# Decoder block: order of the FFN's up pairs and down units in phases of eight and four, weight splits three rounds later

### What does this kernel compute?

```python
h2 = rmsnorm(x, g_ffn[l])
up = causal_depthwise_conv(jnp.einsum('bsd,df->bsf', h2, w_up[l]), w_conv[l], b_conv[l])
gate, val = jnp.split(up, 2, axis=-1)
x = x + jnp.einsum('bsf,fd->bsd', jax.nn.silu(gate) * val, w_down[l])
...
return rmsnorm(x, g_final)
```

### What does the change do?

The order of the FFN becomes: eight up pairs, four down units, then three times four pairs and four units, then two pairs and six units. It was: seven pairs, then two units and two pairs in turn, six units at the end. A down unit i is split in round i + 3 instead of round i (on ScalarE it was a round earlier), with the last units made up in the last two rounds: round 20 splits 17, 18 and 19, round 21 splits 20 and 21. Rings and slots keep their sizes.

```diff
--- before.py
+++ after.py
@@ -72,18 +72,16 @@
 U_AB = U_G + 2 * KD
 U_O = U_AB + KD
 U_F = U_O + KD
-DOWN_LAG = 7
+FFN_UPS = (8, 4, 4, 4, 2)
+FFN_DOWNS = (2, 2, 2, 2, 3)
 
 
 def ffn_order():
 
-    order = [("up", p) for p in range(DOWN_LAG)]
-    up = DOWN_LAG
-    for j in range(NF // 2):
-        order.append(("down", j))
-        for _ in range(min(2, NF - up)):
-            order.append(("up", up))
-            up += 1
+    order, up, down = [], 0, 0
+    for ups, downs in zip(FFN_UPS, FFN_DOWNS):
+        order += [("up", up + i) for i in range(ups)] + [("down", down + j) for j in range(downs)]
+        up, down = up + ups, down + downs
     return order
 
 
@@ -96,6 +94,7 @@
 RAW = 8
 SPLIT = [U_PV + i for i in range(KA)] + [DOWN[i] for i in range(NF)]
 SPLIT_AT = {u: i for i, u in enumerate(SPLIT)}
+SPLIT_LAG = 3
 WARMUP = 12
 WARMUP2 = 6
 RING = 5
@@ -370,6 +369,10 @@
 
             return ps[:, slot(job), 0:2 * TOK].rearrange("p (b n) -> p b n", b=2)
 
+        def split_after(p):
+
+            return max(p + 1 - SPLIT_LAG, 0) if p < NF - 2 else p
+
         def up_of(p):
 
             return ups[:, p % 2, :, :] if p < UNSCALED else pair_of(f"p{p}")
@@ -572,14 +575,13 @@
                 act.activation(f_hi[:, p % NF_BUF, :], conv[:, p % NC_BUF, 0, :], ACT.Copy).then_inc(s_fhi, 1)
 
 
-            hi(KA, KA + 1)
             for p in range(NF):
                 taps2(p)
                 if p:
                     hidden_hi(p - 1)
-                if p + 1 < NF:
-                    hi(KA + p + 1, KA + p + 2)
+                hi(KA + split_after(p - 1), KA + split_after(p))
                 silu(p)
+            hi(KA + split_after(NF - 1), KA + NF)
             hidden_hi(NF - 1)
 
 
@@ -841,11 +843,14 @@
                     up_out(p)
                 if p:
                     hidden(p - 1)
-                lo(KA + p, KA + p + 1)
+                if p < NF - 1:
+                    lo(KA + split_after(p - 1), KA + split_after(p))
                 if p:
                     hidden_lo(p - 1)
                 taps(p)
+            lo(KA + split_after(NF - 2), KA + split_after(NF - 1))
             hidden(NF - 1)
+            lo(KA + split_after(NF - 1), KA + NF)
             hidden_lo(NF - 1)
```

### What did one profiled run look like?

How to read it: one execution, slowest core, us unless ns; L and a number is a source line. 1 busy time by engine, 2 the same in 40 slices (tenths; PEclk the granted TensorE clock), 3 DMA queues, 4 the chain that set the end, 5 groups by cost and what they waited for, 6 DMA issues and landing times.

```text
span 240.0 us, 4221 instructions; the slowest of 8 cores (235.0 to 240.0 us)
## 1 busy us (share of the span) xinstructions
PE 227.6 (95%) x1708; PEld 213.3 (89%) x1708; DVE 111.3 (46%) x285; ACT 80.7 (34%) x178; POOL 4.4 (2%) x14
## 2 busy tenths in 40 slices
PE   8899999999999999999999999999699979999990
PEld 8789987999997999999999998999599979999970
DVE  0284550259930113324328474371637083782853
ACT  2240610633523110001027436070733065572642
POOL 1001010100000000000010000000000000000000
PEclk9769999999999999999999999999989999999998
DMA  6999999999986579899976988898947879760002
GB/s 129 223 378 325 329 292 336 347 337 335 332 277 264 180 249 307 279 284 300 360 279 244 288 302 288 279 341 270 298 160 329 284 313 296 281 231 0 0 1 87
DMA packets 9609, 62.61 MB, mean 261 GB/s; under 512 B 1224, under 2 KB 1517, under 8 KB 2422
## 3 DMA queue, kind: packets, MB, share of 16 engines
q1 hardware_dynamic: 9292, 62.07, 77.4%
q10 hardware_dynamic: 298, 0.27, 0.4%
HBM read 61.81 MB, written 0.54 MB: 260 GB/s over the span
## 4 chain that ended last, share of the span: by engine, by line
PE 78%; DMA 12%; DVE 5%; issue 2%; ACT 1%; SPq 0%; ACTq 0%; DVEq 0%
PE ps L899 59%; DMA raw<-in_weights 9%; DMA brow<-in_bucket_rows 3%; PE aux L881 2%; PE aux L883 2%; PE aux L882 2%; DVE w_lo L605 2%; DVE conv L814 2%; PE ps L882 2%; PE ps L881 2%; PE ps L883 2%; PE aux L931 1%; PE aux L977 1%; PE aux L996 1%; PE aux L986 1%
## 5 line engine op out<-in xcount | busy, mean ns | idle before, releaser
L899 PEld LDWEIGHTS ps<-h2r,raw 128*128 128x128 f32 x576 | 67.7, 194 | 5.6 <-DVE conv L814 5.0
L899 PE MATMUL ps<-h2r,raw 128*128 128x130 f32 x576 | 68.6, 279 | 4.2 <-DVE conv L814 4.2
L899 PE MATMUL ps<-h,raw 128*128 128x130 f32 (+1 forms) x544 | 68.5, 286 | 0.0
L899 PEld LDWEIGHTS ps<-h,raw 128*128 128x128 f32 x544 | 65.3, 193 | 2.0 <-issue 0.6
L454 ACT ACTIVATE w_hi<-raw 128x1024 fp32r<-128x1024 f32 x26 | 27.1, 1052 | 48.6 <-DMA raw<-in_weights 41.2
L605 DVE TENSOR_TENSOR w_lo<-raw,w_hi 128x1024 fp32r<-128x1024 f32 x26 | 31.9, 1235 | 0.0
L828 DVE TENSOR_TENSOR conv<-conv 128x128 f32<-128x128 f32 x22 | 6.4, 292 | 45.1 <-ACT conv L566 44.0
L814 DVE SCALAR_TENSOR_TENSOR conv<-ps,par,conv 128x128 f32<-128x128 f32 x72 | 20.1, 342 | 0.0
L881 PE MATMUL aux<-w_hi,f_lo 128*128 128x512 f32 x44 | 18.0, 410 | 0.5 <-DVE f_lo L832 0.5
L883 PE MATMUL aux<-w_hi,f_hi 128*128 128x512 f32 x44 | 17.2, 392 | 0.0
L882 PE MATMUL aux<-w_lo,f_hi 128*128 128x512 f32 x44 | 17.2, 390 | 0.0
(11 more groups left out here) (146 smaller groups left out, 193.1 us busy)
## 6 DMA issues: line engine op xcount, KB each, us to landing
raw<-in_weights SPq DMA_DIRECT2D x55, 1024.0 KB, 7.7
xt<-in_x SPq DMA_DIRECT2D x2, 516.0 KB, 7.5
raw<-in_weights SPq DMA_DIRECT2D x2, 512.0 KB, 9.7
band<-band_rows SPq DMA_DIRECT2D x1, 1024.0 KB
gfin<-in_g_final SPq DMA_DIRECT2D x1, 512.0 KB, 8.0
out_dram<-outbuf SPq DMA_DIRECT2D x1, 352.0 KB, 2.9
wsT<-in_w_s SPq DMA_DIRECT2D x1, 256.0 KB, 14.8
out_dram<-outbuf ACTq DMA_DIRECT2D x1, 160.0 KB, 2.7
```

Source lines behind the costliest of these rows:

```text
L899: mm = pe.matmul(dst, w_tile(u, at0 + k), acts[:, k, cols], start=k == 0, stop=k == kn - 1)
```

### How long did it take before?

| | |
|---|---|
| median of 2 runs | 240.32 us (239.44 to 241.2) |
| the profiled execution's own time | 241.73 us |
| span of its slowest core (core 1) | 240.0 us |
| spans of the 8 cores | 235.0 to 240.0 us |
| busy: TensorE / weight loads / VectorE / ScalarE | 95% / 89% / 46% / 34% |
| moved by DMA | 62.61 MB, mean 261 GB/s |
| chain that ended last | PE 78%, DMA 12%, DVE 5% |

### Did it help?

New time over old: 0.9854, so faster.

The kernel after takes 236.89 us (median of 11 runs, lowest 236.04) where the kernel before takes 240.86 us (median of 10 runs in the same sessions, lowest 239.23). Its ratio to before is 0.9854, 95% interval 0.9824 to 0.9884: 1.5% faster, about 3.5 us.

What follows compares the result with a forecast made beforehand. TensorE, working nearly without a break in the FFN, was taken to set the time. 240.3 - 4.2 - 1.7 + 2.5 = 236.9 us, plus 0.4 for another core perhaps being slowest: 237.3 us, range 235.4 to 240.4.

Steps and rivals of the forecast that it cites:

- Step 1: FFN, before up pairs: splits three rounds later remove TensorE's waits on late conv taps; all 4.2 us counted as saved.
- Step 2: FFN stretch at granted clock 0.83, pair spanning 5.50 us: 1.7 us of clock saved, in full only on the slowest core.
- Step 3: End of FFN: pairs 20 and 21 together, five splits in rounds 20 and 21; about 3 us idle, +2.5 us.
- Step 4: Weight loads in the FFN: weights stay ahead by up to eight chunks, so no time was added for them.
- The rival that put the time at 242 us: FFN weight loads: down chunks freed later, loads start later, 5 us of waits for up weights; no chance of its own.

### Why was the prediction right, and where steps of it were off?

**The main cause.** Before, ScalarE and VectorE split a down unit's weights in round p = i of the hidden tiles (ScalarE even a round earlier), and those weights landed some pairs later: ScalarE waited up to 8.9 us for one chunk on core 1. It held everything behind the split, the taps came late, the PSUM slots stayed full, and TensorE idled 2.5 to 4.4 us before up pairs, depending on the core. Splitting three rounds later removes that. With the later splits alone, in the old order, the kernel took 233.24 us (ratio 0.9757), ScalarE waited at most 1.2 us for weights instead of 38 to 42, and no wait before an up pair was left. With the new order alone it was no faster (ratio 1.0077, from three runs of 239.06 to 242.27 us), and TensorE's waits only moved to the down units. The whole change lands between, at 0.9854, because the new order costs part of the gain.

The FFN stage on TensorE, from pair 4 to the last product, shows the whole account:

| order of the FFN | splits | stage, us |
|---|---|---|
| of before | of before | 100.5 (median of 99.2 to 102.6) |
| phases | of before | 101.7 (median of 99.7 to 106.0) |
| phases | late (the change) | 98.5 |
| phases, last two pairs apart | late | 96.4 |
| of before | late | 95.4 |
| phases | late, ScalarE's half a round earlier | 94.75 |

**Step 1, the waits before up pairs go (4.2 us): right, but not for the whole reason given.** No core of the kernel after has one. The forecast had the weights of a late split still landing after its round begins, with a phase of four down units covering that wait. In the trace ScalarE hardly waits (0.5 to 2.3 us in all, none on one core), and the late splits in the old order, which has no such phase, left no wait before up pairs either. Recorded idle time understates such a wait: before, the pair behind one spans 3.85 us on core 3, and a pair in an unbroken block takes 3.66. Core 3's stage was 100.6 us before, 5.9 us over the gapless 94.75, with 4.4 us of recorded idle in five waits, so by this estimate each wait cost some 0.3 us on top. In the kernel with the new order and the old splits ScalarE waited 12.33 us for one weight chunk on core 7, and VectorE then 11.82 us for the silu that stood behind that split on ScalarE. This agrees with what the Trainium skill says in "Perfetto Trace Analysis", section "Tensor Engine Instruction (MATMUL, LD_WEIGHTS)", that ScalarE and VectorE are strictly first in, first out: no later work overtakes the held split.

**Step 2, 1.7 us of clock come back on the slowest core: right for two cores.** Cores 1 and 4 before had a window at a granted clock of 0.83 behind a wait of over 2 us. The pair behind it spans 5.50 us there against 3.85 behind the other waits, 1.65 us more. Their stages were 102.6 and 102.4 us, against 99.2 to 101.4 on the others. After the change no 10 us window of the FFN is below 1.00 on any core, and all eight stages agree within 0.05 us. Since the metric is the slowest core, evening them out counts: the median core's span fell by 2.7 us (236.25 to 233.55), the slowest one's by 5.1 us in the two profiled executions. Of these 5.1 us, 1.0 is an earlier start of the stage (131.96 and 130.93 us), which the change doesn't touch.

**Step 3, five late splits behind the last pairs make about 3 us of idling: the cause right, the size too large.** The idling measured 1.91 us, so +1.4 and not +2.5 us over before. The forecast had unit 20 ready 11.1 us and the last hidden tile 12.9 us after the end of pair 20; the trace shows 10.3 and 11.9. With only two down units put between the last two pairs, this idle time was gone and the stage 2.1 us shorter (96.4 us).

**Missed: the split's two halves in one round.** The forecast put nothing for it. The old code let ScalarE make `w_hi` (the rounded part of the weights) a round ahead of VectorE's `w_lo` (the rest), and a round that nothing held took 2.8 us (on core 1 the taps of two rounds start at 171.41 and 174.19). The new loop puts both in the same round, one behind the other, and a round with a split takes 4.4 us, longer than an up pair (3.66 us). Over the first eight pairs the rounds fall behind, and TensorE waits 1.03 us for unit 3's `w_lo`. It also has its part in the late end, which needs both this and the last two pairs together. With ScalarE's half moved one round earlier and nothing else, TensorE had no wait left, the stage fell from 98.5 to 94.75 us and the kernel took 232.83 us (ratio 0.9732). The missed 1.03 us and the 1.1 us too many of step 3 nearly cancel. That is luck, and part of why the forecast of 237.3 us is so close to the measured 236.89.

From the slowest core before to the slowest after, the stage fell from 102.56 to 98.51 us, by 4.05. The terms: -4.2 for the waits, -1.65 for the clock, +1.41 for the end, +1.03 for the missed wait, and an estimated -0.6 because three waits stand where five did, at 0.3 us each; together -4.0. The forecast's terms make -4.2 - 1.7 + 2.5 = -3.4.

**Step 4, DMA stays covered: right.** The rival that put the time at 242 us, up pairs waiting for weights because down chunks are freed later, didn't happen: in none of the traces does TensorE wait for a weight load in the FFN.

**The order.** The forecast charged the phases for the end only. With the late splits in place, going from the old order to the phases costs 3.1 us of the stage (95.4 to 98.5), 1.03 + 1.91 - 0.26 = 2.7 us of it as recorded idle time. In the old order two pairs and two units take 2 x 3.66 + 2.75 = 10.1 us, 5.0 us per round, and 4.4 us fit; in a phase of pairs only 3.66 us per round are there, and they don't. With rounds of 2.8 us the phases have no wait either (94.75 us); the old order was not run with such rounds.

### What carries over to other kernels?

When a helper engine prepares an operand in program order, place the preparation after the operand's landing and before its use, and keep apart the halves that two engines do: a split that stands in the same round on both makes them wait for each other in turn. Compare the length of a helper's round with the work of the main engine between two rounds in each phase, not on average: grouping work of one kind makes the short phases the limit. An engine's waiting time is no cost by itself (in the kernel with the shortest FFN stage, 94.75 us, ScalarE waited 19.3 us for weights). Look instead for the gaps of the main engine and for what ends each of them, as the Trainium skill advises in "Perfetto Trace Analysis", section "Optimization Strategy"; here they led to a conv tap before the change and to `w_lo` and `f_lo` after it.

### What was not expected of the hardware?

A wait of TensorE cost more than its recorded idle time, by an estimate about 0.3 us each. On core 3 before it is (5.9 - 4.4) / 5; in the kernel after, three waits of 2.94 us in all go with a stage 3.8 us over the gapless 94.75, again 0.3 us each. Of this, 0.19 us is seen in the first pair behind a wait, which spans 3.85 instead of 3.66 us.

Behind every wait of 2.2 us or more the granted clock fell: behind 2.23 and 2.56 us on cores 1 and 4 before, and behind 2.31 to 2.85 us on four cores with the new order alone. On core 1 it was 0.50 from 173 to 176 us, the lower level (1.2 instead of 2.4 GHz), and the pair there spans 5.50 us. Waits of 1.8 to 2.1 us went either way with the new order alone: it fell behind 1.83 us on core 0 and 2.03 us on core 7, but not behind 1.82, 1.98 and 2.02 us on cores 6, 2 and 4. Behind waits of 1.7 us and less it stayed at 1.00 throughout the FFN.
